# A two-layer trunk with routed experts: the transposed one-hot is compared from picked token numbers

**Trace summary.** How to read it: one execution, slowest core, us unless ns; L and a number is a source line. 1 busy time by engine, 2 the same in 40 slices (tenths; PEclk the granted TensorE clock), 3 DMA queues, 4 the chain that set the end, 5 groups by cost and what they waited for, 6 DMA issues and landing times.

```text
span 1579.8 us, 21900 instructions
## 1 busy us (share of the span) xinstructions
PE 1525.8 (97%) x8898; PEld 948.7 (60%) x8898; DVE 565.5 (36%) x1009; ACT 414.4 (26%) x655; POOL 34.5 (2%) x30
## 2 busy tenths in 40 slices
PE   7999999999999999999789999999999999999996
PEld 7899996444454444445388999864444444544542
DVE  4567735222222222222545577351222222212224
ACT  4545422121111112112235544221111211211111
POOL 0101000000000000000001110000000000000000
PEclk9999999999999999999989999999999999999998
DMA  8543458799999999699733544587999999996991
GB/s 292 175 170 138 153 206 374 288 426 424 415 421 414 405 417 414 244 414 419 282 107 107 187 161 160 210 331 317 426 425 416 419 401 416 419 411 249 415 412 75
DMA packets 79741, 495.86 MB, mean 314 GB/s; under 512 B 6080, under 2 KB 11456, under 8 KB 46656
## 3 DMA queue, kind: packets, MB, share of 16 engines
q1 hardware_dynamic: 77392, 491.31, 76.9%
q10 hardware_dynamic: 2288, 3.67, 0.7%
HBM read 493.92 MB, written 1.05 MB: 313 GB/s over the span
## 4 chain that ended last, share of the span: by engine, by line
PE 94%; DVE 2%; DMA 2%; ACT 1%; issue 1%; SPq 0%; DVEq 0%
PE bank L1406 28%; PE bank L1252 19%; PE bank L1432 14%; PE bank L1361 8%; PE bank L1378 8%; PE bank L1322 4%; PE bank L1209 3%; PE bank L1191 2%; DMA ring_w<-in_w_in 2%; PE bank L1418 1%; PE bank L1393 1%; PE bank L1369 1%; ACT w_hi L594 1%; PE bank L1264 1%; PE bank L1290 1%
## 5 line engine op out<-in xcount | busy, mean ns | idle before, releaser
L1252 PE MATMUL bank<-x_hi,w_hi 128*128 128x256 f32 x688 | 198.4, 288 | 3.5 <-ACT arena L646 1.9
L1252 PE MATMUL bank<-x_lo,w_hi 128*128 128x256 f32 x688 | 195.4, 284 | 0.0
L1252 PE MATMUL bank<-x_hi,w_lo 128*128 128x256 f32 x688 | 195.3, 284 | 0.0
L1126 DVE SCALAR_TENSOR_TENSOR hid<-hid,gate_s,bank 128x256 f32<-128x256 f32 x64 | 30.8, 481 | 399.7 <-ACT hid L707 399.7
L1406 PE MATMUL bank<-arena 128*64 128x512 f32 x768 | 170.1, 595 | 0.0
L1406 PE MATMUL bank<-gu_a,arena 128*64 128x512 f32 x768 | 170.1, 595 | 0.0
L1140 DVE TENSOR_TENSOR y_lo<-bank,y_hi 128x512 fp32r<-128x512 f32 x128 | 88.6, 692 | 225.3 <-ACT y_hi L713 225.3
L777 DVE TENSOR_TENSOR w_lo<-ring_w,w_hi 128x2048 fp32r<-128x2048 f32 x63 | 143.9, 2288 | 66.3 <-ACT w_hi L594 66.2
L1361 PE MATMUL bank<-onehot,xg_hi 128*128 128x256 f32 x512 | 139.9, 306 | 4.0 <-DVE onehot L946 4.0
L713 ACT CAST y_hi<-bank 128x512 fp32r<-128x512 f32 x128 | 74.9, 585 | 246.1 <-PE bank L1432 246.1
L1252 PEld LDWEIGHTS bank<-x_hi,w_hi 128*128 128x128 f32 x688 | 132.7, 193 | 7.5 <-issue 4.0
(11 more groups left out here) (186 smaller groups left out, 1996.4 us busy)
## 6 DMA issues: line engine op xcount, KB each, us to landing
gu_a<-in_expert_w_gate_up SPq DMA_DIRECT2D x24, 4096.0 KB, 13.7
arena<-in_expert_w_gate_up SPq DMA_DIRECT2D x24, 4096.0 KB, 14.6
ring_w<-in_expert_w_gate_up SPq DMA_DIRECT2D x32, 2048.0 KB, 10.9
ring_w<-in_w_in SPq DMA_DIRECT2D x25, 2048.0 KB, 8.6
dn_a<-in_expert_w_down SPq DMA_DIRECT2D x24, 2048.0 KB, 12.1
arena<-in_expert_w_down SPq DMA_DIRECT2D x24, 2048.0 KB, 11.2
dn_c<-in_expert_w_down SPq DMA_DIRECT2D x16, 2048.0 KB, 11.7
ring_w<-in_w_out SPq DMA_DIRECT2D x4, 2048.0 KB, 7.9
```

The lines of the kernel that those rows point to most:

```text
L1252: ins = mm(b[:, S * c:S * c + S], lhs, rhs, start=(k == 0 and a + w == 0), stop=(k == KD - 1 and a == 1))
```

**Timings so far.**

| What | Value |
|---|---|
| Time, median of 3 runs (lowest to highest) | 1582.39 us (1580.69 to 1586.14) |
| Profiled execution, time / span | 1581.64 us / 1579.8 us |
| Busy: TensorE matmul / weight load | 1525.8 us (97%) / 948.7 us (60%) |
| Busy: VectorE / ScalarE | 565.5 us (36%) / 414.4 us (26%) |
| Granted TensorE clock, mean | 0.989 |
| DMA over the span | 495.86 MB, mean 314 GB/s |
| Chain that ended last, by engine | PE 94%, DVE 2%, DMA 2%, ACT 1%, issue 1% |

**Reference program.**

```python
h = x_pad[t] @ w_gate_up[ex]                      # the expert's tokens, 1024 -> 2 x 256
h = jax.nn.silu(h[:, :EXPERT_DIM]) * h[:, EXPERT_DIM:]
y = (h @ w_down[ex]) * g[:, None]                 # 256 -> 1024, times the token's gate
out = jnp.zeros((n + 1, d), y.dtype).at[row_tok].add(y.reshape(rows, d))
```

**Modification.** The turn by the identity is dropped. For each 128 tokens, the moving operand of the small matmul is now 6 columns wide: the four gate columns of the two experts, and twice the token's number plus one (from a new constant, `token`). The two matmuls add into the same 6 columns of the bank. VectorE sums a gate's two parts for each expert, copies the picked token number to `token_s`, and later compares a new constant row of the numbers 1 to 256 (`tokens`) with it, which gives the transposed one-hot. An empty slot picks 0 and matches no token. The semaphore `gate_s_ready` now goes up by three in a step.

```diff
-                      ("earlier", GROUPS * GROUPS), ("ones", P), ("ramp", 4 * 16), ("before", P)):
+                      ("earlier", GROUPS * GROUPS), ("ones", P), ("ramp", 4 * 16), ("token", TT), ("tokens", S), ("before", P)):
...
-        turn_pick = sb("turn_pick", [P, TT, P + 8], F32R)
+        picks = sb("picks", [P, TT, 2, 6], F32R)
+        token_s = sb("token_s", [P, 1])
...
-                v.tensor_copy(turn_pick[:, :, 4:P + 4], ident.unsqueeze(1).to_broadcast([P, TT, P])).then_inc(setup_done, 1)
+                v.tensor_copy(picks[:, :, :, 4:6], const("token").unsqueeze(2).unsqueeze(3).to_broadcast([P, TT, 2, 2])
+                              ).then_inc(setup_done, 1)
...
-                    v.tensor_copy(turn_pick[:, :, (P + 4) * u:(P + 4) * u + 4].rearrange("p t (e a) -> p t e a", e=2),
+                    v.tensor_copy(picks[:, :, u, 0:4].rearrange("p t (e a) -> p t e a", e=2),
                                   gate_parts[:, :, bass.ds(col + 2 * u, 2), :]).then_inc(gates_ready, 1)
...
-                    turned = bank_t[:, 0:TT * (P + 4)].rearrange("p (t n) -> p t n", t=TT)
                     for e in range(2):
                         rows = slice(SLOTS * e, SLOTS * e + SLOTS)
-                        at_gate = P * odd + 2 * e
-                        ins = v.tensor_reduce(gate_s[rows, :], turned[rows, :, at_gate:at_gate + 2],
-                                              mybir.AxisListType.XY, ALU.add)
-                    ins.then_inc(gate_s_ready, 1)
+                        v.tensor_reduce(gate_s[rows, :], bank_t[rows, 2 * e:2 * e + 2], AX, ALU.add).then_inc(gate_s_ready, 1)
+                    v.tensor_copy(token_s[:], bank_t[:, 4:5]).then_inc(gate_s_ready, 1)
...
-                    dve.wait_ge(gate_s_ready, n + 1)
+                    dve.wait_ge(gate_s_ready, 3 * n + 3)
...
-                    v.tensor_copy(onehot_t[:].rearrange("p (t n) -> p t n", t=TT),
-                                  turned[:, :, 4 - 4 * odd:P + 4 - 4 * odd]).then_inc(onehot_t_ready, 1)
+                    v.tensor_scalar(onehot_t[:], const("tokens"), token_s[:, 0:1], None, ALU.is_equal).then_inc(onehot_t_ready, 1)
...
                     for t in range(TT):
-                        ins = mm(bank_t[:, (P + 4) * t:(P + 4) * t + P + 4], onehot[:, t, cols],
-                                 turn_pick[:, t, 4 * odd:4 * odd + P + 4], start=True, stop=True)
+                        ins = mm(bank_t[:, 0:6], onehot[:, t, cols], picks[:, t, odd, :], start=(t == 0), stop=(t == TT - 1))
                     ins.then_inc(slots_turned, 1)
...
+    put("token", 1.0 + p[:, None] + P * np.arange(TT)[None, :])
+    put("tokens", 1.0 + np.arange(S)[None, :])
```

**Predicted.** The prediction took TensorE to bound the expert steps, with DMA close behind. Saving 0.08 to 0.15 us a step, 5 to 10 us in all and likeliest 7 us, gave 1576 us, range 1570 to 1583.

**Outcome.** Change in run time: -0.2%.

The kernel with the change took 1579.51 us (median of 14 runs, 1577.25 to 1582.41), against 1582.43 us of the kernel before (14 runs). The ratio is 0.998, with a 95% interval of 0.9972 to 0.9988: faster by 1.9 to 4.4 us at 1582.4 us. The forecast was faster, but by 6.4 us.

The account below looks back on a forecast made before the run.

Parts of the forecast that it names:

- TensorE sets the pace of the expert steps: In the 64 expert steps TensorE is the limit: its records leave no gap across 200 us of the second layer.
- VectorE's part neither costs nor saves: VectorE's changed operations all fall under the up projection (7.09 us) or the down projection, so they change the time by nothing.
- DMA stands close behind and may take some of the gain: In the expert stage DMA moves 411 of 425 GB/s seen, about 3% of room; taking most gain leaves about 1581 us.
- The size of what stays: Head of each step: of 0.32 us, 0.17 to 0.24 us stays for the new pair, saving 0.08 to 0.15 us.
- let the first weight load hide under the matmuls before: Of the two weight loads that stay at each step's head, the first can hide under earlier matmuls; no separate size given.
- two transposes: Nearest rows used as bounds: two 128-column transposes with loads took 0.15 us to the next group, less than half for columns.
- That the time falls: Whole kernel: faster by over 0.3% at a chance of 0.57, within 0.3% at 0.36, slower at 0.07.
- The strongest way to slower: Bare weight loads, and comparison or semaphore steps ahead of TensorE's next step, add some 0.1 us a step: 1589 us.

**Why the prediction was right in direction and wrong in size.**

**The main cause of the measured outcome.** The change shortens two small matmuls from 132 to 6 moving columns, but only the second one's columns had been on TensorE's line. In the kernels before and after alike, the second matmul's 128x128 weight load starts 0.11 to 0.12 us after the first's, and the first matmul's columns run meanwhile. The up projection's load starts 0.07 us after the record of that second load ends when the second matmul moves 132 columns, and 0.02 us after it when the second moves 6. With only the first matmul made wide again the kernel kept its gain (1579.16 us, 0.9981 of before); with only the second made wide again it lost all of it (1582.16 us, 1.0005). The gain is the second matmul's 126 columns, 0.056 us a step, 3.6 us in 64 steps. The gather gives back about 1.0 us of it (0.49 us over 30 steps in either layer); 2.9 us was measured between the medians.

**That TensorE sets the pace of the expert steps** was right. Its records leave no gap across 200 us before and after, and a kernel with one of the two small matmuls left out, and with it the gates and numbers of half the tokens, fell to 1573.88 us.

**That VectorE's part neither costs nor saves** was right. With the comparison on VectorE kept and both matmuls wide again the kernel took 1582.79 us, 1.0002 of before. The comparison takes 0.35 us, and VectorE then idles 2.14 us.

**That DMA stands close behind and may take some of the gain** was a fair reserve that was not needed: its rate went from 411 to 413 GB/s with the change, and to 418 GB/s with one small matmul less.

**The size of what stays, and so of what the columns were worth,** was the step that failed. Of the 0.32 us a step from the first small matmul to the up projection, the prediction kept 0.17 to 0.24 us for the new pair, so that 0.08 to 0.15 us a step would go, likeliest 7 us in all. Measured were 0.31 us in odd steps and 0.21 us in even ones, 0.26 us on average, and a saving of 0.056 us. It counted the columns of both matmuls as a saving, and the first one's were free. It also let the first weight load hide under the matmuls before. That holds in even steps, where the load starts some 0.12 us ahead of its matmul, under the gather; in odd steps, behind the down projection, load and matmul start together, which is 0.10 us a step that stays, before the change and after it. The second load hides in neither: one small matmul with its 128x128 load of `onehot` is worth 0.11 us, as leaving one out showed (0.31 to 0.20 us and 0.21 to 0.10 us).

The estimate had come from two transposes, which took 0.15 us from their start to that of the gather behind them, and it had put less than half of that down to columns. The 0.08 to 0.15 us that it then took off are half to all of the 0.15 us; its own share would have kept the saving below 0.08 us, where it was measured. Nor did the 0.15 us hold all that the transposes cost. The gather's first matmul starts at 1314.96, and the next ones of the kernel before are:

```profile
1315.16 0.28 PE L1361 MATMUL bank<-onehot,xg_lo 128*128 128x256 f32 x1
1315.28 0.28 PE L1361 MATMUL bank<-onehot,xg_hi 128*128 128x256 f32 x1
```

The first distance is 0.20 us and the second 0.12 us, so that about 0.08 us fell behind the row that was read. The rows of the small matmuls themselves were nearer: in the kernel before, the second small load already started 0.10 us after the first, which is longer than the 0.06 us that 126 columns turned out to be worth.

The Trainium skill ("TensorE: Matmul & The Clock Gate", section "LDWEIGHTS (loading the stationary operand)") puts a weight load at its columns divided by 1.2, in ns; for 128 columns that is an estimate of 107 ns. The distance of the two small loads agrees in odd steps, with 0.108 us, while the record of one load is 0.19 us long. The section "Back-to-back issue gap" of the same page of the Trainium skill puts the gap of a matmul by itself at its columns divided by 2.4, plus 2.5, in ns, and at about 25 ns for up to 64 columns; from 132 columns to 6 that is 33 ns less, an estimate. The second small matmul did start 0.03 us sooner behind a narrow first one, which was worth nothing here; the up projection behind a narrow second one started 0.06 us sooner, which is more than the estimate.

**That the time falls** came true for the reason given, columns off TensorE's line, but the 0.2% fell among the outcomes within 0.3%, to which the prediction had given a chance of 0.36, against 0.57 for faster by more. That the time lies in the forecast range shows little, as the range held the old time too.

**The strongest way to slower**, with bare weight loads and VectorE's operations adding 0.1 us a step, did not come. The bare load in it was real, but it had been there before as well.

**What stays open.** Why the gather is slower by 0.016 us a step was not tried. It is slower in every kernel with the change: with both matmuls wide again it took 63.02 us over 30 steps, against 62.71 us before, and that stage was 0.3 us longer than before. So about 0.3 us a layer does not hang on the width of the small matmuls. Nor do the runs tell why the up projection's load, which is for tiles of 64 columns, waits for the columns of the small matmul ahead of it when the second small load does not.

**What to carry to other kernels.**

In a run of small matmuls that each load weights of their own, look at the distance from the start of one load to the start of the next: where it does not depend on the columns (0.11 us here for 128x128, at 6 and at 132 columns), cutting them saved nothing, and only the last matmul of the run, in front of an operation with 64-column weights, showed its columns. What paid was one load less, 0.11 us a step here, against 0.06 us for 126 columns less in each of two matmuls. A term worked out from a similar operation should be held against the start-to-start times of the operation itself, and followed past the next start.

**What the runs showed of the hardware.**

A step in which the small matmuls come right behind the down projection (weights of 64 columns) pays 0.10 us more than one in which a gather comes between: 0.37 against 0.27 us before, 0.31 against 0.21 us after, 0.20 against 0.10 us with one small matmul. In the step with the gather, the gather pays it: its first two matmuls start 0.22 us apart (1317.80 and 1318.02) and the next 0.12 us. It is thus paid on entry from the 64-column weights, by the small matmuls in one step and by the gather in the other. Counted from the start of the first small load, the two steps hardly differ (0.37 and 0.38 us before, 0.31 and 0.33 us after): in the step with the gather that load runs under the gather's last matmul. A first matmul of 132 columns ahead of a second with its own load took no more time than one of 6 columns: 0.32 and 0.21 us against 0.31 and 0.21 us. A second matmul of 132 columns held the up projection's load until 0.07 us after its own load's record, one of 6 columns until 0.02 us after it.
